# Transposing unnormalized rows ahead of two projections and applying the root mean squares to the products

## The diff under test

`R_IN2` and `R_PG` now transpose `h` itself, and only the gain is applied on the way. Six of the eight rounds of `R_IN2` run inside `O1` (two after each of the first three jobs has been added to `h`), the last two after the third tile of `IN2`; likewise six of `R_PG` inside `DN` and two after the first tile of `PP`. Row-shaped products of `IN2` are multiplied by the roots (`ST[:, 40:42]`) as ScalarE empties PSUM. For feature-shaped products (the convolution's input, kind "F") TensorE spreads the roots over all partitions, into `RB`, by two small matmuls, and VectorE multiplies each group of four by it; the factor 0.5 of the convolution's silu moves into its weights and bias, which takes one VectorE operation out of each group. The gate's tanh takes half the root as its scale. The buffers `Z`, `XBC`, `XST`, `XDT` and others move, since the high and low parts of `IN2` now lie 4096 columns further on, and the high and low parts of `p` get buffers of their own. The normalization in front of the up projection stays.

```diff
-            R_IN2: norm_rounds(16),
+            R_IN2: row_rounds(H, 16, 4096),
             R_O2: row_rounds(Y, 64, 0) + row_rounds(Q2, None, 4096),
             R_UP: norm_rounds(32),
-            R_PG: norm_rounds(48, 4096),
+            R_PG: row_rounds(H, 48, 0),
...
-            phase(N_O1, N_IN2, gate_rows, job_squares(J_O1, JUNK), R_O1)
+            def later_o1(j, back):
+                job_squares(J_O1, JUNK)(j, back)
+                if back in (5, 7):
+                    one_round(R_IN2, 2 * (j - J_O1) + back // 7)
+
+            phase(N_O1, N_IN2, gate_rows, later_o1, R_O1)
             job_squares(J_O1, JUNK)(J_O1 + 3, 3)
 
             def out_in2(j):
                 c, w, kind = JOBS2[j - J_IN2]
                 b = banks_of(j)
+                if j == J_IN2:
+                    act.wait_ge(rstd, 7)
...
-                    ins = copy(dst, b[t][:, 0:w])
+                    ins = nc.scalar.activation(dst, b[t][:, 0:w], ACT.Copy, scale=ST[:, 40 + t:41 + t])
                 ins.then_inc(evac, 1)
 
             def later_in2(j, back):
                 c, w, kind = JOBS2[j - J_IN2]
                 if w == 32 and back == 3:
                     act.wait_ge(dt_t, 1)
-                    copy(DTR, banks_of(j)[1][:, 0:64].rearrange("p (t h) -> p t h", t=NT)).then_inc(evac, 1)
+                    for t in range(NT):
+                        ins = nc.scalar.activation(DTR[:, t, :], banks_of(j)[1][:, 32 * t:32 * t + 32], ACT.Copy,
+                                                   scale=ST[:, 40 + t:41 + t])
+                    ins.then_inc(evac, 1)
+                if j == J_IN2 and back == 4:
+                    act.wait_ge(rb_ps, 1)
+                    copy(RB[:, :], bank[2][:, 0:256]).then_inc(rb_ready, 1)
...
-                if kind == "F" and back == 4:
+                if kind == "F" and back == 5:
                     q = (c - 2048) // W
-                    act.wait_ge(evac, j + 1)
+                    act.wait_ge(xb_ready, q + 1)
...
-                    nc.scalar.activation(CVE[:, q % 2], CV[:, q % 2], ACT.Tanh, scale=0.5).then_inc(cve_ready, 1)
-
-            phase(N_IN2, N_O2, out_in2, later_in2, R_IN2)
+                    nc.scalar.activation(CVE[:, q % 2], CV[:, q % 2], ACT.Tanh).then_inc(cve_ready, 1)
+
+            for n in range(N_IN2 + 2, N_IN2 + 5):
+                split(n)
+            one_round(R_IN2, 6)
+            one_round(R_IN2, 7)
+            phase(N_IN2, N_O2, out_in2, later_in2, begin=N_IN2 + 5)
...
+                    if back in (5, 7):
+                        one_round(R_PG, 2 * (j - J_DN) + (back - 5) // 2)
 
             phase(N_DN + 2, N_PP, lambda j: None, later_dn, begin=N_DN + 9)
             job_squares(J_DN, JUNK3)(J_DN + 3, 3)
+            one_round(R_PG, 6)
+            one_round(R_PG, 7)
...
+            act.wait_ge(rstd, 15)
+            own(nc.scalar.activation(ST[:, 42:44], ST[:, 40:42], ACT.Copy, scale=0.5))
 
             def out_pg(j):
                 if j > J_PG:
                     act.wait_ge(evac, j)
                 for t in range(NT):
-                    ins = nc.scalar.activation(SG[:, t, :], banks_of(j)[t][:, :], ACT.Tanh, scale=0.5)
+                    ins = nc.scalar.activation(SG[:, t, :], banks_of(j)[t][:, :], ACT.Tanh, scale=ST[:, 42 + t:43 + t])
                 ins.then_inc(se_exp, 1)
 
-            phase(N_PG, N_END, out_pg, None, R_PG)
+            phase(N_PG, N_END, out_pg)
...
-            phase(N_O1, N_IN2, out_o1, None, R_O1)
+            def later_o1(j, back):
+                if back in (5, 7):
+                    one_round(R_IN2, 2 * (j - J_O1) + back // 7)
+
+            phase(N_O1, N_IN2, out_o1, later_o1, R_O1)
 
             def normalize(src, col, k, dst):
                 dve.wait_ge(rstd, k)
@@ -1480,8 +1517,6 @@
                     for t in range(NT):
                         ins = ts_(dst[:, t, c:c + W], src[:, t, c:c + W], ST[:, col + t:col + t + 1], None, ALU.mult)
                     ins.then_inc(xn_ready, 1)
-
-            normalize(H, 40, 7, XN)
...
+                if back == 4:
+                    if q == 0:
+                        dve.wait_ge(rb_ready, 1)
+                    x = xbc(4 * q, 4)
+                    own(tt_(x, x, over_heads(RB[:, :], 4), ALU.mult))
+                    dve.sem_inc(xb_ready, 1)
...
-                    e = CVE[:, q % 2]
-                    own(stt(e, e, 1.0, CV[:, q % 2], ALU.add, ALU.mult))
+                    own(stt(xbc(4 * q, 4), CVE[:, q % 2], 1.0, CV[:, q % 2], ALU.add, ALU.mult))
                     dve.sem_inc(cv_used, 1)
-                    ins = ts_(XBC[:, 4 * q:4 * q + 4, :], e, 0.5, None, ALU.mult)
                     if q == 5:
-                        ins.then_inc(hd_ready, 1)
-
-            phase(N_IN2, N_O2, None, later_in2, R_IN2)
+                        dve.sem_inc(hd_ready, 1)
...
+                if j < J_DN + 3 and back in (5, 7):
+                    one_round(R_PG, 2 * (j - J_DN) + (back - 5) // 2)
 
             phase(N_DN + 2, N_PP, add_h(J_DN), later_dn, begin=N_DN + 9)
-
-            def later_pp(j, back):
-                if j == J_PP and back == 3:
-                    normalize(H, 40, 15, XN)
-
-            phase(N_PP, N_PG, None, later_pp)
+            one_round(R_PG, 6)
+            one_round(R_PG, 7)
+            phase(N_PP, N_PG)
...
+            PG_ROUND = {N_DN + 22 * (k // 2 + 1) + 3 + 2 * (k % 2): k for k in range(6)}
+
+            IN2_ROUND = {N_O1 + 8 * (k // 2 + 1) + 3 + 2 * (k % 2): k for k in range(6)}
...
+                        if n == N_IN2 + 3:
+                            pe.wait_ge(evac, J_IN2)
+                            one_round(R_IN2, 6)
+                            one_round(R_IN2, 7)
+                        if N_IN2 <= n < N_IN2 + 8:
+                            pe.wait_ge(xl_ready, R_IN2 + n - N_IN2 + 1)
+                        if n in IN2_ROUND:
+                            if IN2_ROUND[n] == 0:
+                                pe.wait_ge(s_gt, 4)
+                            pe.wait_ge(evac, J_O1 + 1 + IN2_ROUND[n] // 2)
+                            one_round(R_IN2, IN2_ROUND[n])
...
+                        if n in PG_ROUND:
+                            pe.wait_ge(evac, J_DN + 1 + PG_ROUND[n] // 2)
+                            one_round(R_PG, PG_ROUND[n])
                         if n == N_DN + 22:
                             pe.wait_ge(s_p, 16)
                             one_round(R_PP, 0)
+                        if n == N_IN2 + 8:
+                            pe.wait_ge(rstd, 7)
+                            for tt in range(NT):
+                                ins = mm(bank[2][:, tt * P:(tt + 1) * P], ST[:, 40 + tt:41 + tt].to_broadcast([P, P]),
+                                         ID[:, :], start=True, stop=True)
+                            ins.then_inc(rb_ps, 1)
...
-            pe.wait_ge(evac, J_IN2)
-            jobs(N_IN2, J_IN2, IN2_T, 256, kinds=[j[2] for j in JOBS2], moving=R_IN2, normalized=2)
+            jobs(N_IN2, J_IN2, IN2_T, 256, 4096, kinds=[j[2] for j in JOBS2])
...
-            jobs(N_PP, J_PP, PP_T, 256, 0)
-            pe.wait_ge(evac, J_PP)
-            jobs(N_PG, J_PG, PG_T, 256, 4096, moving=R_PG, normalized=10)
+            for j in range(4):
+                n = N_PP + j
+                pe.wait_ge(evac, J_PP + j - 1)
+                tile(n, n % RING, lambda: token_major(banks_of(J_PP + j), NT, 2, 0, 1, 256, 0, W, n % RING, PXH, PXL))
+                if j == 0:
+                    pe.wait_ge(evac, J_PP)
+                    one_round(R_PG, 6)
+                    one_round(R_PG, 7)
+            pe.wait_ge(xl_ready, R_PG + 8)
+            jobs(N_PG, J_PG, PG_T, 256)
```

More of the change, by code:

```diff
@@ L171, in build @@
         JUNK = at("junk", 24576, [P, D])
-        Z = at("z", 16384, [P, NT, D])
+        Z = at("z", 12288, [P, NT, D])
         Q2 = at("q2", 20480, [P, NT, D])
         KV2 = at("kv2", 24576, [P, NT, 1024])
-        XBC = at("xbc", 31744, [P, 24, 256])
+        XBX, XBB = at("xbc_x", 27648, [P, 16, 256]), at("xbc_bc", 35840, [P, 8, 256])
+        RB = at("root_rows", 47360, [P, 256])
         CV = at("conv_tmp", 37888, [P, 2, 4, 256])
@@ L182, in build @@
         RT2 = at("rope_tmp2", 47104, [P, 4, 64])
-        XST = at("xs_t", 12288, [P, NT, D])
-        XDT = at("x_dt", 27648, [P, NT, D])
+        XST = at("xs_t", 16384, [P, NT, D])
+        XDT = at("x_dt", 31744, [P, NT, D])
         CBT = at("cbt", 26624, [P, NT, 4, P])
@@ L193, in build @@
         FRQ = at("freq", 50640, [P, 8])
[L194 to L197, removed]
+        XDEC = at("x_dec", 27648, [P, D])
+        PREV = at("prev_t", 29696, [P, D])
+        QT2 = at("qt2", 16384, [P, 16, 256])
+        KT2 = at("kt2", 27648, [P, 8, 2, 256])
         PR2 = at("probs2", 35840, [P, 2, 512])
@@ L212, in build @@
         PIN = at("p_in", 47104, [P, NT, 256])
+        PXH, PXL = at("p_hi", 49152, [P, 512], FR), at("p_lo", 49664, [P, 512], FR)
         PE_ = at("pe", 37888, [P, NT, D])
@@ L289, in build @@
```

(79 more changed lines are left out.)

## What the kernel has to compute

```python
def _rmsnorm(x, g):
    xf = x.astype(jnp.float32)
    y = xf * lax.rsqrt(jnp.mean(xf * xf, axis=-1, keepdims=True) + EPS)
    return (y * g.astype(jnp.float32)).astype(x.dtype)

# end of the first block
    x = x + gt_x * (jnp.concatenate([oa, ob, oc, od], axis=-1) @ w_out[l])
...
# second block
        a_in = _rmsnorm(h, attn_norm_g[i])
        proj = a_in @ w_in[i]
        z, xbc, dt_raw, q, k, v = jnp.split(proj, [o1, o2, o3, o4, o5], axis=-1)
        xbc = jax.nn.silu(_causal_dwconv(xbc, conv_w[i], conv_b[i]))
...
        h = h + (jax.nn.silu(g_ff) * u_ff) @ w_down[i]
        gate = jax.nn.sigmoid(_rmsnorm(h, ple_norm_g[i]) @ w_ple_gate[i])
        pe = _rmsnorm(p[i] @ w_ple_proj[i], ple_post_g[i])
        h = h + gate * pe
```

## Baseline

| | |
|---|---|
| median time | 2332.29 us (2330.69 to 2333.79, 3 runs) |
| the profiled execution: time, span | 2332.4 us, 2330.5 us |
| granted TensorE clock, mean | 0.986 |
| TensorE matmul busy | 2221.3 us, 95% |
| VectorE busy, ScalarE busy | 1406.6 us (60%), 1019.7 us (44%) |
| chain that ended last | PE 88%, DVE 6%, ACT 2%, DMA 2%, issue 1% |
| TensorE's waits for `xn` (two of them) | 12.1 us in total, longest 6.9 us |
| TensorE's waits for the low parts of a gained round | 9.3 us in total (4), longest 5.6 us |
| 770 to 780 us of the span | PE busy 3.10 us of 10.00, granted clock 0.75 |
| 2224 to 2255 us of the span | PE busy 25.43 us of 31.00, granted clock 0.89 |
| 880 to 1032 us (inside `IN2`) | PE busy 152.00 us of 152.00, DVE 110.22, ACT 74.13 |

### Profiler output for the unedited kernel

The page is one execution under the profiler, slowest core; times in us unless marked ns, Lnnn a source line. Parts: engine busy times, 40 slices in busy tenths (PEclk is TensorE's granted clock), DMA queues, the critical chain, the costliest instruction groups (busy, mean ns, idle before and its releaser), DMA issues.

```text
span 2330.5 us, 30054 instructions
## 1 busy us (share of the span) xinstructions
PE 2221.3 (95%) x11342; PEld 1826.4 (78%) x11342; DVE 1406.6 (60%) x2089; ACT 1019.7 (44%) x1525; POOL 95.0 (4%) x100
## 2 busy tenths in 40 slices
PE   5999999998799899999879999999999999999998
PEld 1577888996568788888659888788888888888877
DVE  2248655544745576676566544678777787644465
ACT  3243242334544444555456544444444444433353
POOL 1000000002000021000010000000000000000000
PEclk8999999999999999999999999999999999999999
DMA  9966655552035466556400566456665665656654
GB/s 362 347 215 223 208 184 171 148 148 66 1 109 171 136 190 204 180 181 195 131 1 2 157 201 194 140 181 190 186 197 173 189 182 187 203 190 199 198 163 163
DMA packets 209081, 399.80 MB, mean 172 GB/s; under 512 B 15257, under 2 KB 23965, under 8 KB 208012
## 3 DMA queue, kind: packets, MB, share of 16 engines
q1 hardware_dynamic: 205520, 386.71, 52.7%
q0 software_dynamic: 2160, 7.20, 1.3%
q10 hardware_dynamic: 1292, 4.41, 0.5%
HBM read 395.25 MB, written 3.01 MB: 171 GB/s over the span
## 4 chain that ended last, share of the span: by engine, by line
PE 88%; DVE 6%; ACT 2%; DMA 2%; issue 1%; POOL 0%; SPq 0%; DVEq 0%; ACTq 0%
PE bank L1832 52%; PE bank L1842 18%; PE bank L1844 9%; DMA ada_ring<-in_w_ada 2%; PE bank L1976 1%; PE bank L1925 1%; PE bank L2131 1%; PE bank L1942 1%; PE bank L2024 1%; PE bank L2144 1%; DVE wlo L1124 1%; PE bank L2013 1%; PE bank L1934 1%; DVE px L1200 0%; DVE st L1327 0%
## 5 line engine op out<-in xcount | busy, mean ns | idle before, releaser
L1832 PE MATMUL bank<-whi,xhl 128*128 128x512 f32 (+2 forms) x3808 | 1147.7, 384 | 16.5 <-DVE xhl L1171 9.3
L1124 DVE TENSOR_TENSOR wlo<-raw,whi 128x1024 fp32r<-128x1024 f32 (+2 forms) x649 | 773.4, 1204 | 563.1 <-ACT whi L678 545.1
L678 ACT ACTIVATE whi<-raw 128x1024 fp32r<-128x1024 f32 (+2 forms) x649 | 665.6, 1047 | 737.8 <-PE bank L1832 427.0
L1832 PEld LDWEIGHTS bank<-whi,xhl 128*128 128x128 f32 x3808 | 704.4, 188 | 156.7 <-DVE wlo L1124 10.9
L1832 PE MATMUL bank<-wlo,xhl 128*128 128x512 f32 (+2 forms) x1904 | 727.4, 382 | 0.0
L1842 PE MATMUL bank<-xhl,whi 128*128 128x512 f32 x1792 | 634.4, 399 | 0.3 <-DVE xhl L1171 0.3
L1844 PE MATMUL bank<-xhl,wlo 128*128 128x256 f32 x1792 | 503.4, 281 | 0.0
L1832 PEld LDWEIGHTS bank<-wlo,xhl 128*128 128x128 f32 x1904 | 358.5, 188 | 67.8
L1842 PEld LDWEIGHTS bank<-xhl,whi 128*128 128x128 f32 x1792 | 337.0, 188 | 84.5 <-DVE xhl L1171 0.7
L1844 PEld LDWEIGHTS bank<-xhl,wlo 128*128 128x128 f32 x1792 | 338.8, 189 | 0.0
L769 ACT ACTIVATE probs<-bank,st 128x512 f32<-128x512 f32 (+2 forms) x96 | 48.1, 507 | 67.1 <-DVE st L1333 39.6
(11 more groups left out here) (305 smaller groups left out, 1450.8 us busy)
## 6 DMA issues: line engine op xcount, KB each, us to landing
raw<-in_w_in SPq DMA_DIRECT2D x216, 512.0 KB, 4.3
raw<-in_w_up SPq DMA_DIRECT2D x176, 512.0 KB, 3.7
raw<-in_w_out SPq DMA_DIRECT2D x96, 512.0 KB, 4.6
raw<-in_w_down SPq DMA_DIRECT2D x88, 512.0 KB, 4.7
ada_ring<-in_w_ada SPq DMA_DIRECT2D x64, 512.0 KB, 10.4
gate_w<-in_w_ada SPq DMA_DIRECT2D x32, 512.0 KB, 3.8
raw<-in_w_ple_gate SPq DMA_DIRECT2D x32, 512.0 KB, 4.7
raw<-in_w_in SPq DMA_DIRECT2D x16, 384.0 KB, 3.3
```

The source lines that it names most:

```text
L678: nc.scalar.activation(whi[:, slot, 0:size], raw[:, slot, 0:size], ACT.Copy).then_inc(hi_ready, 1)
L1124: tt_(wlo[:, slot, 0:size], raw[:, slot, 0:size], whi[:, slot, 0:size].bitcast(F32), ALU.subtract).then_inc(lo_ready, 1)
L1832: ins = mm(b4[tt][:, 0:width], x[:, o:o + P], w, start=k == 0 and i == 0, stop=k == last and i == 2)
```

## On the chip

Run time stayed within half a per cent, down by 0.29%.

The change took 2325.62 us (median of 7 runs, 2323.45 to 2332.35); the kernel before, timed beside it, 2333.50 us (7 runs). The ratio is 0.9971, 95% interval 0.9959 to 0.9982: 7.9 us, or 0.3%, faster. The forecast was 2320.5 us with a range of 2315.5 to 2325.5 us; the time lies 0.12 us outside it, and the gain is two thirds of what was forecast.

The account below looks back on a forecast made before the run. TensorE was taken to bound the kernel except at the two hand-overs, where it waits for the norm. About 7 us plus about 4 us, groups nothing: 11 to 12 us off 2332.3, so 2320.5 us, range 2315.5 to 2325.5 us.

Parts of the forecast that it names:

- The hand-over into the second input projection: From the output projection's last matmul to the ninth tile: 8.6 us of 35.2 us lost; net gain about 7 us.
- a stall of 1 us: Into the second input projection: ScalarE sums the last squares before rounding the third tile, estimated to cost 1 us.
- two small matmuls of 0.5 us: Into the second input projection: two added small matmuls for the roots cost some 0.5 us.
- The hand-over into the gate: First transposes to end of first gate tile: 7.3 of 11.8 us lost, largely to ScalarE's squares; net gain about 4 us.
- The stalls forecast at 2.5 and 0.7 us: At the gate: squares of p hold up the third tile about 2.5 us, the four tiles before 0.7 us more.
- The convolution groups: VectorE's multiply per group replaces the one by 0.5 at little more cost; TensorE saturated, VectorE has room: counted as nothing.
- The strongest way to the other side: Six convolution groups: longer, later VectorE steps delay low parts, TensorE stalls some 3 us each; about 2338 us; slower 0.04.

## Afterwards

### Why the prediction was wrong

The prediction put the gain at 11 to 12 us and the time at 2320.5 us; measured were 7.9 us and 2325.62 us, 0.12 us past its upper bound. Timed again, the change took 2324.12 us, inside the range, so on which side of the bound it falls is a matter of spread. The term of 3.5 us that was missing from the sum does not depend on it. Point by point:

- **The hand-over into the second input projection, forecast at about 7 us: right.** It was argued that eight tiles and eight rounds took 35.2 us where 26.6 us were work, and that a stall of 1 us and two small matmuls of 0.5 us would come back. The stretch from the first gate copy to the last copy of keys and values went from 218.5 to 210.8 us, 7.7 us less. The wait of 6.85 us for normalized rows went, the granted clock in the 10 us behind it rose from 0.75 to 1.00, the stall left was 1.08 us, and the matmuls for the roots took 0.61 us.
- **The hand-over into the gate, forecast at about 4 us: right.** The stretch from the transposes of p to the end of its last product went from 290.5 to 286.3 us, and with the gate's half of the change alone the kernel took 2328.38 us, 4.3 us less than before. The stalls forecast at 2.5 and 0.7 us were 2.26 and 0.79 us.
- **The convolution groups, counted at nothing: this step failed.** It said that the multiply by the roots replaces the one by 0.5, that TensorE is saturated and VectorE has room. These are average loads, and they were true: VectorE is busy 107.84 of 152 us there, less than before. But the change also moved the work in each group by one tile step. ScalarE's tanh thereby came behind its copies out of PSUM instead of ahead of them, and VectorE's closing operation, which waits for the tanh, came between two low parts. Ahead, the tanh ran while ScalarE waited for TensorE to finish the job. Behind, it holds the next roundings back by about 1.0 us, 2.0 us where a table load goes with it; the closing operation adds 1.4 us, and the lead of the weight tiles over TensorE (how long before TensorE needs it a low part is ready), 2.3 us at that place, is used up. The stretch from the last copy of keys and values to the first copy of z, which holds the six groups, grew from 156.9 to 160.4 us, 3.5 us, half of it at the one place with the table load.
- **The strongest way to the other side named the groups, but half of the cause and the wrong size.** It had later, longer VectorE steps stalling TensorE by some 3 us in each group. The steps of VectorE alone stall nothing: with only the tanh one step earlier, and all else as in the change, TensorE did not wait and the stretch was 157.3 us. The longest stall was 1.03 us.
- **About 1 us more** is lost between the first copy of z and the transposes of p (956.3 to 957.3 us). It goes with the clock: in the 100 us that begin 100 us after the first copy of z the granted clock is 0.93 in the three traces where this stretch takes 957.3 to 957.6 us, and 0.95 in the five where it takes 956.1 to 956.7 us, two of them of the changed kernel with one thing moved or left out. Why the clock differs, and whether the change has a part in it, is open.

The main cause of the outcome: the waits for the norm at two hand-overs go, worth 7.7 and 4.2 us, and the convolution's tanh, now late, with the closing operation behind it gives 3.5 us of it back; with the 1 us just named that is 7.4 us in the traces beside 7.9 us measured. That it is the order and, for the most part, not the multiply was shown from three sides. With the tanh and the operation behind it one step earlier, all multiplies kept, the stretch was 156.8 us and the kernel took 2318.73 us. With the multiplies left out and the tanh late it was 159.4 us, so the multiply takes 1.0 us of the 3.5, and only while the tanh is late. And the kernel before, given the late order and nothing else, went from 2332.73 to 2337.97 us. With the tanh back in its place the change is worth 10.8 us by the traces, from the gate copy on, close to the 11 to 12 us that the prediction had summed up for the two hand-overs. The medians give 14.0 us; where the other 3.2 us come from is open.

### What to carry to other kernels

When a norm only scales rows, transpose the raw rows while the projection ahead still runs, and scale the products as they leave PSUM: what is won is the wait at the hand-over and the low clock behind it, less whatever the scaling engine still does first. When work is put into a fixed schedule by step numbers, check for each engine what every shifted operation now stands behind; an operation that filled a wait for free delays all that stands behind it by its full length once it is on the other side of that wait. Add up such lengths over all engines that a weight tile passes and compare the sum with the lead of the ring at that step, not the average load with the time available.

### What the runs showed of the hardware

The same kernel took 9.6 us more or less up to one instruction: the first gate copy began at 709.3 us in the first profiled execution of the change and at 699.7 us when it was profiled again; in the kernel before it was 701.9 us. In the one that began late the granted clock was 0.95 from 100 to 200 us, where the kernel before and the second execution had 1.00. A single profiled span says little about a change of 0.3%; the stretch from one common instruction to another gave 1614.8 us in both traces of the change.

The granted clock followed the waits. Before the change it was 0.75 from 770 to 780 us, around a wait of 6.85 us, and 0.89 from 2224 to 2255 us, where one wait took 5.57 us; with these waits gone, 1.00 in both places. The stalls left, 1.08 and 2.26 us, did not lower it.

A switch of ScalarE's tables behind other work took 1.30 us from the start of the load to the start of the tanh, in the change (965.95 to 967.25 us) as in the kernel before (957.78 to 959.08 us).
